# High parts of more output chunks during attention, and tiles 0 and 1 ahead of tiles 2 and 3 at two layer boundaries

## The chip, the cores and the metric

The kernel runs on one core of a Trainium2 chip. The metric is the device time of one execution in microseconds; the median of several executions is given. The core's engines are named as in the profile: PE (TensorE, with PEld for its weight loads), DVE (VectorE), ACT (ScalarE), POOL (GpSimd) and SP (SyncE, which here only issues transfers).

## What is computed

Two layers of a causal decoder on 512 tokens of width 1024, in float32. Each layer is a mixer and a SwiGLU feed-forward network (hidden width 2816), each wrapped in two RMS norms:

```python
for layer in range(2):
    hn = rms_norm(x, norm_mix_pre[layer])
    m = even_mixer(hn, ...) if layer == 0 else odd_mixer(hn, ...)
    x = x + rms_norm(m, norm_mix_post[layer])
    hn = rms_norm(x, norm_ffn_pre[layer])
    x = x + rms_norm(swiglu(hn, ffn_w_in[layer], ffn_w_out[layer]), norm_ffn_post[layer])
```

The even mixer has four retention heads and four block-sparse attention heads (MOBA; with 512 tokens and blocks of 256, every past block is selected), the odd mixer eight heads of softmax attention with a forget-gate bias (FOX). Every mixer ends with an output projection of 1024 by 1024.

## The kernel before

**Exact products from halves.** Matrix products are made with three matmuls in a reduced float format: high times high, high times low and low times high (`exact`, L1455 to L1457). So each weight chunk (128 by 1024) that SP loads into a ring of 8 places (`w_raw`, with `w_hi` and `w_lo`) is split in two: ACT copies the high half (`high(c)`, L567), then POOL subtracts to get the low half (`low(c)`, L442). Both wait by counting semaphores, and POOL makes the lows of a stage strictly in order of the chunks. A place comes free when PE has counted `chunk_used`. Activations are split in the same way: `turned_high` (ACT, L632) and `turned_low` (DVE, L997).

**Output projections.** The output projection and the second feed-forward product use a Strassen-like scheme of 7 block products. The 14 chunks of an output projection are called OUT0 to OUT0 + 13 in layer 0 and OUT1 to OUT1 + 13 in layer 1; product n uses chunks 2n and 2n + 1 and covers two of the four tiles of 128 tokens at a time. `project_out` exists on PE (the products), DVE (`merge`, L1078, adds their results) and ACT (the highs). The sums of heads that some products need are formed on DVE during attention (`head_sums`, L1055 to L1063) and split by ACT (`side_highs`, L702) and DVE (`side_lows`, L1070).

**Attention.** Scores, softmax, transposes and value products go through a software pipeline of steps n = 0, 1, 2, ..., one unit (a head and a tile of queries) a step, written on PE, DVE and ACT in the same order: DVE adds the bias and finds the maximum (L1112), ACT takes the exponential (L723), DVE normalizes (L1120, L1123), PE transposes (L1731), ACT copies the transposes out (`probs_t`, L734), PE multiplies by the values (L1748). A dictionary says what else an engine does after step n; on ACT that is where `high` of an output chunk can stand. Before the change ACT makes the highs of chunks up to OUT0 + 3 before or during layer 0's attention, and up to OUT1 + 5 in layer 1; the rest follow in `project_out`.

**Boundaries.** Between two stages stands `boundary(b)`, b = 0 to 4, written for POOL, ACT and DVE; boundaries 1 and 3 follow the two output projections and come ahead of the feed-forward networks. For each tile t of 128 tokens the chain is: squares of the two halves of the projection's result (ACT, `half_squares` L593 and `sum_post_squares` L611), the reciprocal root (POOL, `post_rstds` L475, L476), scaling and adding to x (DVE, `half_scale` L959, `post_scale` L966, `post` L976), squares of the new x (ACT, `sum_pre_squares` L627), their reciprocal root (POOL, `pre_rstds` L462, L463), the normed rows (DVE, `pre` L991), eight transposes (PE, `turn` L1494), and the two splits. In between, ACT and POOL make the highs and lows of the next stage's first four chunks, `c0` to `c0 + 3`. Every engine does all this in the order in which it is written; each `wait_ge` holds back all that stands behind it on its engine. The function `own` makes an engine wait for its own instruction.

After the boundary PE runs `first_columns`: the first three chunks are multiplied by tiles 0 and 1 (the first halves, 256 columns), with the transposes of tiles 2 and 3 in between, and then by tiles 2 and 3 (the second halves).

## Time and profile before

| what | value |
| --- | --- |
| median of 3 runs | 1187.13 us |
| lowest and highest run | 1187.09 and 1188.12 us |
| the profiled execution | 1187.56 us |
| its span, from the first to the last instruction | 1185.5 us |
| PE busy | 1161.1 us (98%) |
| DVE busy | 712.2 us (60%) |
| ACT busy | 474.4 us (40%) |
| POOL busy | 508.3 us (43%) |
| mean granted TensorE clock | 0.995 |

The profile is of one execution. Its times are microseconds from the first instruction, unless they are marked as ns. In a timeline a row is one instruction or several alike in a row (x8): its start, its duration, the engine, the line of the kernel, what it writes and reads, and in brackets how long the engine was idle before it and which instruction released it. Rows of neighbouring instructions of one engine can overlap by about 0.1 us.

### The profile page before, as it was taken

To read this page: it belongs to the slowest core of one execution; us is meant where nothing else is said; L and a number is where in the kernel's file an instruction comes from. 1 tells how busy PE (TensorE), PEld (TensorE's weight loads), DVE (VectorE), ACT (ScalarE), POOL (GpSimd) and SP (SyncE) were. 2 spreads that over 40 slices of the span, in tenths; PEclk is the share of its full clock that TensorE was granted. 3 is DMA by queue.
4 is the path that set the end of the run, shared out by engine and by line. 5 is a ranking of instruction groups with operands and counts; after the bars stand their busy time and mean duration, and the time that the engine had idled before them with its cause. 6 is when DMAs were issued, how large, how long until landed. Compare 5 with 4: busy or idle time off the path is not lost.

```text
span 1185.5 us, 14108 instructions
## 1 busy us (share of the span) xinstructions
PE 1161.1 (98%) x5386; PEld 957.4 (81%) x5386; DVE 712.2 (60%) x939; ACT 474.4 (40%) x737; POOL 508.3 (43%) x282
## 2 busy tenths in 40 slices
PE   8999999979999999999999999999999999999998
PEld 6888886778888888888888888677988888888886
DVE  3786358464565566577455845876365546656673
ACT  5211347554233222175554333665523222225642
POOL 5745541676444454300467443009744445440004
PEclk9999999989999999999999999999999999999999
DMA  7899702626887332366664243025478843235663
GB/s 273 300 329 336 242 9 72 196 89 227 310 286 274 126 104 88 97 185 194 194 269 135 93 153 104 26 71 196 150 257 287 301 175 106 88 97 151 194 195 118
DMA packets 73460, 210.40 MB, mean 177 GB/s; under 512 B 5523, under 2 KB 5779, under 8 KB 73024
## 3 DMA queue, kind: packets, MB, share of 16 engines
q1 hardware_dynamic: 69496, 196.45, 49.7%
q10 hardware_dynamic: 3912, 13.27, 3.3%
q8 instruction: 31, 0.51, 0.2%
q14 instruction: 21, 0.17, 0.0%
HBM read 176.12 MB, written 34.89 MB: 178 GB/s over the span
## 4 chain that ended last, share of the span: by engine, by line
PE 73%; DVE 2%; ACT 1%; DMA 1%; issue 1%; POOL 1%; DVEq 0%; POOLq 0%; ACTq 0%
PE ps L1455 24%; PE ps L1457 24%; PE ps L1456 24%; DMA w_raw<-weights 1%; PE ps L1748 1%; PE ps L1713 1%; PE ps L1494 0%; POOL w_lo L442 0%; DVE x L976 0%; PE ps L1731 0%; DVE h_lo L997 0%; DVE ps L1112 0%; DVE work L1123 0%; DVE gate_x L991 0%; ACT h_hi L690 0%
## 5 line engine op out<-in xcount | busy, mean ns | idle before, releaser
L442 POOL TENSOR_TENSOR w_lo<-w_raw,w_hi 128x1024 fp32r<-128x1024 f32 (+1 forms) x191 | 463.3, 2437 | 624.7 <-ACT w_hi L567 623.0
L1455 PE MATMUL ps<-h_hi,w_hi 128*128 128x512 f32 (+1 forms) x1008 | 385.4, 382 | 7.5 <-DVE h_lo L997 7.5
L567 ACT ACTIVATE w_hi<-w_raw 128x1024 fp32r<-128x1024 f32 x252 | 257.1, 1032 | 328.1 <-DMA w_raw<-weights 210.5
L1457 PE MATMUL ps<-h_hi,w_lo 128*128 128x512 f32 (+1 forms) x1008 | 383.8, 381 | 0.0
L1456 PE MATMUL ps<-h_lo,w_hi 128*128 128x512 f32 (+1 forms) x1008 | 383.7, 381 | 0.0
L1455 PEld LDWEIGHTS ps<-h_hi,w_hi 128*128 128x128 f32 x1008 | 191.5, 190 | 43.7 <-DVE h_lo L997 8.0
L1456 PEld LDWEIGHTS ps<-h_lo,w_hi 128*128 128x128 f32 x1008 | 191.4, 190 | 35.7 <-issue 0.2
L1457 PEld LDWEIGHTS ps<-h_hi,w_lo 128*128 128x128 f32 x1008 | 191.4, 190 | 35.5
L1156 DVE TENSOR_TENSOR prod<-work,ps 128x512 f32<-128x512 f32 x44 | 30.3, 688 | 192.7 <-ACT work L755 192.7
L1457 PE MATMUL ps<-w_hi,prod_r 128*128 128x512 f32 x308 | 119.8, 389 | 0.0
L755 ACT ACTIVATE work<-ps 128x512 f32<-128x512 f32 x44 | 26.3, 598 | 219.7 <-PE ps L1457 219.7
L1182 DVE TENSOR_TENSOR w_lo<-w_raw,w_hi 128x1024 fp32r<-128x1024 f32 (+1 forms) x60 | 65.4, 1132 | 32.2 <-ACT w_hi L567 32.2
L1455 PE MATMUL ps<-w_hi,h_hi 128*128 128x512 f32 x208 | 82.4, 396 | 0.1
L1457 PE MATMUL ps<-w_hi,h_lo 128*128 128x512 f32 x208 | 81.1, 390 | 0.0
L1456 PE MATMUL ps<-w_lo,h_hi 128*128 128x512 f32 x208 | 81.0, 389 | 0.0
L1137 DVE TENSOR_TENSOR stage<-stage 128x512 f32<-128x512 f32 x30 | 70.7, 2357 | 1.0
L1455 PE MATMUL ps<-w_hi,prod_r 128*128 128x512 f32 x176 | 68.6, 390 | 0.0
L1456 PE MATMUL ps<-w_lo,prod_r 128*128 128x512 f32 x176 | 68.5, 389 | 0.0
L1457 PEld LDWEIGHTS ps<-w_hi,prod_r 128*128 128x128 f32 x308 | 57.8, 188 | 12.0
L1146 DVE TENSOR_TENSOR prod<-prod 128x256 f32<-128x256 f32 x22 | 48.8, 2220 | 0.0
L1455 PEld LDWEIGHTS ps<-w_hi,h_hi 128*128 128x128 f32 x208 | 39.1, 188 | 9.1 <-POOL w_lo L442 1.0
L1457 PEld LDWEIGHTS ps<-w_hi,h_lo 128*128 128x128 f32 x208 | 39.0, 188 | 8.3
(171 smaller groups left out, 1386.7 us busy)
## 6 DMA issues: line engine op xcount, KB each, us to landing
w_raw<-weights SPq DMA_DIRECT2D x140, 512.0 KB, 3.4
stage<-fold_w SPq DMA_DIRECT2D x22, 1024.0 KB, 8.3
fold_t<-stage SPq DMA_DIRECT2D x22, 1024.0 KB, 5.4
w_raw<-fold_t SPq DMA_DIRECT2D x40, 512.0 KB, 4.2
w_raw<-fold_w SPq DMA_DIRECT2D x30, 512.0 KB, 4.1
stage<-fold_o SPq DMA_DIRECT2D x8, 1024.0 KB, 8.0
fold_ot<-stage SPq DMA_DIRECT2D x8, 1024.0 KB, 5.2
w_raw<-fold_ot SPq DMA_DIRECT2D x16, 512.0 KB, 3.9
```

The lines of the kernel that those rows point to most:

```text
L442: nc.gpsimd.tensor_tensor(w_lo[:, c % RING, 0:n], w_raw[:, c % RING, 0:n], w_hi[:, c % RING, 0:n].bitcast(F32), ALU.subtract).then_inc(lo_ ...
L567: nc.scalar.activation(w_hi[:, c % RING, 0:n], w_raw[:, c % RING, 0:n], ACT.Copy).then_inc(hi_done, 1)
L755: nc.scalar.activation(work[:, p % 2, :], ps[:, 2 * p if p < 2 else 1 + 4 * (p % 2), :], ACT.Silu).then_inc(silu_done, 1)
L1137: own(nc.vector.tensor_tensor(w12, w22, w12, ALU.subtract))
L1146: own(nc.vector.tensor_tensor(a21, a11, a21, ALU.subtract))
L1156: nc.vector.tensor_tensor(prod[:, p // FH:p // FH + 4:3, p % FH, :], halves_of(work[:, p % 2, :], 2 * P), halves_of(ps[:, up_bank, :], 2 * ...
L1182: nc.vector.tensor_tensor(w_lo[:, c % RING, 0:n], w_raw[:, c % RING, 0:n], w_hi[:, c % RING, 0:n].bitcast(F32), ALU.subtract).then_inc(vec ...
L1455: mm(to, held[0], moved[0], start=start, stop=False, skip_group_check=more)
L1456: mm(to, held[0], moved[1], start=False, stop=False, skip_group_check=more)
L1457: return mm(to, held[1], moved[0], start=False, stop=stop, skip_group_check=more)
L1713: last = mm(ps[:, bank, 0:(i + 1) * P], q[:, h, cols(i)], k[:, h, 0:(i + 1) * P], start=True, stop=True)
L1748: last = mm(ps[:, 5 + 2 * (hd % 2), j * P:SEQ], v[:, j, h * HEAD:(h + 1) * HEAD], probs_t[:, h % 2, j, j * P:SEQ], start=j == 0, stop=j == ...
```

## The change

Four things change. The semaphore `first_row` is new.

1. ACT makes more highs during attention: OUT0 + 4 to OUT0 + 7 after steps 8, 13, 18 and 20 of layer 0's, OUT1 + 6 and OUT1 + 7 after steps 14 and 24 of layer 1's. `project_out` on ACT starts with OUT0 + 8 and OUT1 + 8.
2. Product 4 of the output projection is made for its first tile with both chunks and then for its second tile, instead of chunk by chunk; PE counts `first_row` after the first. DVE merges, scales and adds tile 0 as soon as that is there.
3. At boundaries 1 and 3 POOL, ACT and DVE take tiles 0 and 1 through both norms and the splits before the later steps of tiles 2 and 3. DVE's part of the boundary is no longer called on its own (the two calls are taken out) and now stands at the end of `project_out`, among the last merges.
4. In `first_columns` PE makes the transposes of tiles 2 and 3 both after the second chunk; before, those of tile 2 stood after the first chunk and those of tile 3 after the second.

Boundary 2 keeps its order.

```diff
@@ POOL, boundary @@
                     half_eps(b, 0, 2)
-                else:
-                    half_eps(b)
+                    post_rstds(b, 0)
+                    low(c0)
+                    post_rstds(b, 1)
+                    pre_rstds(b, 0)
+                    pre_rstds(b, 1)
+                    low(c0 + 1)
+                    half_eps(b, 2, 4)
+                    post_rstds(b, 2)
+                    post_rstds(b, 3)
+                    low(c0 + 2)
+                    pre_rstds(b, 2)
+                    pre_rstds(b, 3)
+                    low(c0 + 3)
+                    return
+                half_eps(b)
                 post_rstds(b, 0)
                 post_rstds(b, 1)
                 if b < 4:
                     low(c0)
                     pre_rstds(b, 0)
                     pre_rstds(b, 1)
-                    if b in (1, 3):
-                        half_eps(b, 2, 4)
                     low(c0 + 1)
...
@@ ACT, sum_post_squares @@
 
-                if b == 4 or t == 1:
+                if b == 4 or t == 1 or (t == 3 and b != 2):
                     act.wait_ge(post_summed, q)
...
@@ ACT, sum_pre_squares @@
                 if b:
-                    act.wait_ge(post_summed, q - 2 if t == 0 else q - 3)
+                    act.wait_ge(post_summed, q - 2 if t == 0 or (t == 2 and b != 2) else q - 3)
                 if b in (1, 3) and t == 2:
                     act.wait_ge(half_summed, 4 * b)
-                if t == 1 or (t and not b):
+                if t == 1 or (t and not b) or (t == 3 and b != 2):
                     act.wait_ge(pre_summed, q)
...
@@ ACT, boundary @@
                     sums(0, True, False)
+                    if b != 2:
+                        high(c0)
                     sums(1, True, False)
-                    high(c0)
+                    if b == 2:
+                        high(c0)
                     sums(0, False, True)
                     sums(1, False, True)
-                    if b in (1, 3):
-                        half_squares(b, (2, 3))
                     high(c0 + 1)
                     turned_high(b, 0)
-                    sums(2, True, False)
-                    high(c0 + 2)
-                    turned_high(b, 1)
-                    sums(2, False, True)
-                    sums(3, True, False)
-                    high(c0 + 3)
-                    sums(3, False, True)
+                    if b != 2:
+                        half_squares(b, (2, 3))
+                        turned_high(b, 1)
+                        sums(2, True, False)
+                        high(c0 + 2)
+                        sums(3, True, False)
+                        high(c0 + 3)
+                        sums(2, False, True)
+                        sums(3, False, True)
+                    else:
+                        sums(2, True, False)
+                        high(c0 + 2)
+                        turned_high(b, 1)
+                        sums(2, False, True)
+                        sums(3, True, False)
+                        high(c0 + 3)
+                        sums(3, False, True)
                     turned_high(b, 2)
...
@@ ACT, layer 0 @@
                 5: lambda: head_high(RET_PLACE[1]), 6: lambda: copy_moba_v(3),
-                11: lambda: head_high(RET_PLACE[2]), 15: lambda: head_high(RET_PLACE[3]), 17: load_gains})
-            project_out(0, OUT0, OUT0 + 4)
+                11: lambda: head_high(RET_PLACE[2]), 15: lambda: head_high(RET_PLACE[3]), 17: load_gains,
+                8: lambda: high(OUT0 + 4), 13: lambda: high(OUT0 + 5), 18: lambda: high(OUT0 + 6), 20: lambda: high(OUT0 + 7)})
+            project_out(0, OUT0, OUT0 + 8)
             boundary(1)
...
@@ ACT, layer 1 @@
 
-            attention(FOX, TILES * MOBA, FOX_PLACE, FOX_BANKS, {5: lambda: high(OUT1 + 5)})
+            attention(FOX, TILES * MOBA, FOX_PLACE, FOX_BANKS, {
+                5: lambda: high(OUT1 + 5), 14: lambda: high(OUT1 + 6), 24: lambda: high(OUT1 + 7)})
             act.dma_start(gain_pre[:], norms[3, 0].partition_broadcast(P)).then_inc(gain_pre_landed, 16)
-            project_out(1, OUT1, OUT1 + 6)
+            project_out(1, OUT1, OUT1 + 8)
             boundary(3)
...
@@ DVE, post and post_add @@
 
+                post_scale(b, t)
+                post_add(b, t)
+
+            def post_add(b, t):
+
                 q = 4 * (b - 1) + t
-                post_scale(b, t)
                 vec.wait_ge(half_scaled, q + 1)
...
@@ DVE, boundary @@
                     return
-                if b == 2:
-                    post(b, 0)
-                    post(b, 1)
+                post(b, 0)
+                post(b, 1)
                 pre(b, 0)
                 pre(b, 1)
-                if b != 2:
-                    half_scale(b, (2, 3))
                 turned_low(b, 0)
...
@@ DVE, project_out @@
                 half_scale(b, (0, 1))
-                for t in range(2):
-                    vec.wait_ge(chunk_used, c0 + 10)
-                    merge(ps[:, 2 * t, :], 2 * t, work[:, t, :])
-                post(b, 0)
+                vec.wait_ge(first_row, layer + 1)
+                merge(ps[:, 0, :], 0, work[:, 0, :])
+                post_scale(b, 0)
+                vec.wait_ge(chunk_used, c0 + 10)
+                merge(ps[:, 2, :], 2, work[:, 1, :])
+                post_add(b, 0)
                 post(b, 1)
+                pre(b, 0)
                 for t in range(2):
                     vec.wait_ge(chunk_used, c0 + 12)
                     merge(ps[:, 5 + 2 * t, :], 5 + 2 * t, work[:, t, :])
+                pre(b, 1)
+                turned_low(b, 0)
+                half_scale(b, (2, 3))
+                turned_low(b, 1)
+                post(b, 2)
+                post(b, 3)
+                pre(b, 2)
+                pre(b, 3)
+                turned_low(b, 2)
+                turned_low(b, 3)
 
...
@@ PE, first_columns @@
                 for i in range(n):
-                    if i == (1 if b else AHEAD - 1):
+                    if i == (n - 1 if b else AHEAD - 1):
                         turn(b, 2)
...
@@ PE, project_out @@
                 pe.wait_ge(merged, seen + 4)
-                product(4)
+                for i in range(2):
+                    last = out_part(layer, 4, i, (0,))
+                last.then_inc(first_row, 1)
+                for i in range(2):
+                    out_part(layer, 4, i, (1,)).then_inc(chunk_used, 1)
                 pe.wait_ge(merged, seen + 6)
```

## Rows read from the trace of the kernel before

**Rows 1.** The profile's page, part 1: busy us, share of the span, instructions.

```profile
PE 1161.1 (98%) x5386; PEld 957.4 (81%) x5386; DVE 712.2 (60%) x939; ACT 474.4 (40%) x737; POOL 508.3 (43%) x282
```

**Rows 2.** Timeline of PE at boundary 1: start us, us, instruction, [idle before, releaser].

```profile
248.13 1.09 PE L1494 MATMUL ps<-ident,out_rows 128*128 128x128 f32 x8 [2.06 <-DVE out_rows L991]
...
255.75 0.58 PE L1455 MATMUL ps<-h_hi,w_hi 128*128 128x256 f32 x1 [4.26 <-DVE h_lo L997]
...
268.83 0.28 PE L1455 MATMUL ps<-h_hi,w_hi 128*128 128x256 f32 x1
```

**Rows 3.** Timeline of PE at boundary 3.

```profile
824.80 1.04 PE L1494 MATMUL ps<-ident,out_rows 128*128 128x128 f32 x8
...
827.06 1.04 PE L1494 MATMUL ps<-ident,out_rows 128*128 128x128 f32 x8
...
831.34 0.39 PE L1455 MATMUL ps<-h_hi,w_hi 128*128 128x256 f32 x1 [3.25 <-DVE h_lo L997]
...
839.57 1.03 PE L1494 MATMUL ps<-ident,out_rows 128*128 128x128 f32 x8
...
843.31 0.28 PE L1455 MATMUL ps<-h_hi,w_hi 128*128 128x256 f32 x1
```

**Rows 4.** Windows, boundary 3: busy us (count) of five engines, granted clock, DMA.

```profile
830.00:835.00 5.00, 3.66 (x18) 3.66 (x19) 3.86 (x5) 2.78 (x5) 4.47 (x6) 0.67 0.00 0
```

**Rows 5.** Timeline of POOL ahead of boundary 1.

```profile
217.38 23.73 POOL L442 TENSOR_TENSOR w_lo<-w_raw,w_hi 128x1024 fp32r<-128x1024 f32 x10 [29.86 <-ACT w_hi L567]
```

**Rows 6.** Lines by form, 804 to 845 us: count, busy us, mean ns, idle before.

```profile
L442 POOL TENSOR_TENSOR w_lo<-w_raw,w_hi 128x1024 fp32r<-128x1024 f32 x11 | 26.3, 2411 | 5.8 <-ACT w_hi L567 5.8
...
L991 DVE SCALAR_TENSOR_TENSOR out_rows<-x,rstd_pre,gain_pre 128x1024 f32<-128x1024 f32 x4 | 5.1, 1283 | 4.0 <-POOL rstd_pre L463 3.2 <-issue 0.8
...
L997 DVE TENSOR_TENSOR h_lo<-ps,h_hi 128x1024 fp32r<-128x1024 f32 x4 | 4.9, 1220 | 1.5 <-ACT h_hi L632 1.5
...
L632 ACT ACTIVATE h_hi<-ps 128x1024 fp32r<-128x1024 f32 x4 | 4.1, 1026 | 3.5 <-PE ps L1494 3.4
...
L611 ACT ACTIVATE squares<-ps 128x512 bf16<-128x512 f32 x4 | 2.4, 596 | 4.2 <-DVE ps L1078 4.0
...
L463 POOL TENSOR_TENSOR rstd_pre<-sum_pre,minus_half 128x1 f32<-128x1 f32 x4 | 2.2, 549 | 0.3
```

**Rows 7.** Timeline of POOL and DVE, three meetings of the two.

```profile
407.11 2.40 POOL L442 TENSOR_TENSOR w_lo<-w_raw,w_hi 128x1024 fp32r<-128x1024 f32 x1 [0.27 <-ACT w_hi L567]
...
407.16 2.63 DVE L1147 TENSOR_TENSOR prod<-prod 128x256 f32<-128x256 f32 x1
...
418.05 0.43 DVE L1147 TENSOR_TENSOR prod<-prod 128x256 f32<-128x256 f32 x1
...
418.07 2.66 POOL L442 TENSOR_TENSOR w_lo<-w_raw,w_hi 128x1024 fp32r<-128x1024 f32 x1 [0.35 <-ACT w_hi L567]
...
822.37 1.28 DVE L991 SCALAR_TENSOR_TENSOR out_rows<-x,rstd_pre,gain_pre 128x1024 f32<-128x1024 f32 x1
...
822.52 1.17 POOL L462 TENSOR_SCALAR sum_pre<-sum_pre 128x1 f32<-128x1 f32 x1 [0.51 <-ACT squares L627]
```

**Rows 8.** Timeline of ACT, DVE and PE in layer 0's attention.

```profile
201.94 0.56 ACT L723 ACTIVATE ps<-ps,minus_max 128x384 f32<-128x384 f32 x1
...
203.11 0.43 DVE L1061 TENSOR_TENSOR side_raw<-side_raw,head_raw 128x256 f32<-128x256 f32 x1
...
204.14 2.17 PE L1748 MATMUL ps<-probs_t,moba_v 128*128 128x512 f32 x6 [0.80 <-DVE side_raw L1063]
```

**Rows 9.** Timeline of ACT and POOL in layer 1's attention, one chunk.

```profile
740.12 1.06 ACT L567 ACTIVATE w_hi<-w_raw 128x1024 fp32r<-128x1024 f32 x1
...
741.25 2.39 POOL L442 TENSOR_TENSOR w_lo<-w_raw,w_hi 128x1024 fp32r<-128x1024 f32 x1 [9.82 <-ACT w_hi L567]
```

**Rows 10.** Timeline of ACT in layer 1's attention, steps 16 and 26.

```profile
759.50 0.66 ACT L723 ACTIVATE ps<-ps,minus_max 128x512 f32<-128x512 f32 x1 [0.33 <-DVE minus_max L1112]
...
775.78 0.56 ACT L723 ACTIVATE ps<-ps,minus_max 128x384 f32<-128x384 f32 x1 [0.99 <-DVE minus_max L1112]
```

More of the change, by code:

```diff
@@ L331, in build @@
         sides_done, side_hi, side_ready = sem("sides_done"), sem("side_hi"), sem("side_ready")
-        first_copied, merged = sem("first_copied"), sem("merged")
+        first_copied, merged, first_row = sem("first_copied"), sem("merged"), sem("first_row")
         vec_step, act_step, pool_step = sem("vec_step"), sem("act_step"), sem("pool_step")
@@ L1343, in _ @@
             project_out(0, OUT0)
-            boundary(1)
             ffn(0)
@@ L1431, in _ @@
             project_out(1, OUT1)
-            boundary(3)
             ffn(1)
```

## The prediction

> **What bounds the kernel now.** I read the page's busy shares first: PE is busy 98% of the span [rows 1], so time can only be won or lost where PE waits or runs slowly. PE's timeline around the two boundaries that the change touches shows both. At boundary 1 PE waits 2.06 us for the normed rows of tile 0 and, after the transposes of tiles 0 and 1, 4.26 us for the low half of tile 1; the second halves of its first three column chunks begin at 268.83 [rows 2]. At boundary 3 there is one wait of 3.25 us, and the second halves begin at 843.31 [rows 3]. The two stretches are the same program 578.88 us apart (the products of the output projection run on PE without a break ahead of both), so I put both on boundary 3's clock: boundary 1's mark is 268.83 + 578.88 = 847.71. After the 3.25 us wait the granted clock was 0.67 over 830 to 835 [rows 4]: about 3.3 us at the lower level (1.2 GHz), which costs half of that, 1.65 us. After the 2.06 us wait PE went on at 2.4 GHz.
>
> Why boundary 1 waits longer shows on POOL: it runs ten low halves without a break from 217.38 to 241.11 [rows 5], and only then the first rstd. At boundary 3, where one chunk more had been done ahead, POOL is free in time.
>
> **The change, part by part.**
>
> *High halves during attention, effect on the boundaries.* With four lows gone from the chain of ten, POOL ends its lows 9.6 us earlier than 241.11 (2.41 each [rows 6]), near 231.5, or a little later if the landing of the last chunk sets it. Boundary 1 then runs like boundary 3; its 2.06 us wait goes. This is the gain. At boundary 3 POOL wasn't late, so nothing is won there by it.
>
> *Tiles 0 and 1 first.* The first two transposes stay where PE reaches them: the second ends at 827.06 + 1.04 = 828.1 [rows 3]. ACT ends the high split of tile 0 at 824.80 + 1.04 + 1.03 = 826.9 [rows 3, 6], does only the two half squares (0.75 each) to about 828.35, then the split of tile 1 (1.03) to 829.35; DVE's low split (1.22) ends at 830.58 [rows 6], as post(2) no longer stands ahead of it. PE starts its column chunks near 830.63 instead of 831.34: 0.7 earlier.
>
> *Tiles 2 and 3 after that.* This is a longer chain than before, and PE now does both transposes ahead of its third chunk. ACT from there: squares of tile 2 (0.7 with its read), a high (1.05 [rows 9]), squares of tile 3 (0.7), to 831.5. POOL: rstd of tile 3 (about 0.9 with the add ahead of it) to 832.45, low(c0+2) for 2.41 to 834.85, the two pre-rstd steps of tile 2 to 835.7 (0.55 is the power) [rows 6]. DVE's normed rows of tile 2 (1.28) take 835.77 to 837.05. POOL's next small step meets them: the same small step that followed such a DVE instruction by 0.15 us took 1.17 us and ended with it [rows 7]. So the rstd of tile 3 is there at about 837.75. In the new order low(c0+3) stands right behind it, with its high half long made, so it starts about 0.1 us before DVE is released for the normed rows of tile 3.
>
> That tie decides. POOL's low reads two SBUF tensors, and so do DVE's normed rows. In rows 7 a DVE instruction with two SBUF inputs that began 0.05 us after a low took 2.63 us, while the same line took 0.43 when it began 0.02 ahead of a low, and the low 2.66. The form L991 itself is shown only in the other role, holding POOL up. So its wait here is bounded by 0 and a whole low, 2.41; I take the upper end, as a lead of 0.1 is beyond the 0.05 of the row. Then low(c0+3) runs to 840.15, the normed rows end 1.1 later (the held row ended 0.28 after the low, 0.15 less than its own 0.43; 1.28 less 0.15) at 841.25, the last transposes start at 841.3, and from them to the second halves it is 843.31 - 839.57 = 3.74 [rows 3]: 845.04. Against boundary 3's 843.31 that is 1.73 later; against boundary 1's 847.71 it is 2.67 earlier. Without the wait both are 2.1 better: 0.37 earlier and 4.77 earlier.
>
> The Trainium skill's page "SBUF — State Buffer", section "SBUF: two separate sides", says that the port pair which VectorE and GpSimd share is an exclusive lock: whichever starts first, a GpSimd operation or a VectorE operation with two SBUF inputs, has it for its whole instruction. By that rule the normed rows wait for the whole low, as I have taken it; without it, 4.2 us of the sum would be gone, and the forecast with it. The rows of this trace agree for tensor-tensor forms and show no case of the normed rows waiting.
>
> *The same tie in layer 0's attention.* POOL's low started 1.13 after its high half began on ACT [rows 9]. High(OUT0+5) takes the place of the ACT instruction at 201.94, so its low starts at about 203.07. DVE's L1061 stands at 203.11 [rows 8]; it has two SBUF inputs, and PE's value products at 204.14 already wait 0.80 us for the sum behind it (L1063). The lead is 0.03 to 0.05 us, between the 0.05 that made DVE wait and the order in which it didn't [rows 7]; both chains start from the same DVE instruction, so delays ahead of it shift both. Bounds: 0 and 2.2 (2.41 less 0.04 and 0.15). I take 2.2, the nearer row. If DVE comes first, its L1070 waits instead, and PE has the value products (over 2.17 us) and more before it needs what is behind that; I put 0.4 on it.
>
> *The other highs cost ACT time where ACT, DVE and PE release each other in turn.* At step 14 of layer 1 a high's 1.06 [rows 9] meets 0.33 of idle ACT time before the next but one exponential [rows 10]: 0.7, less some overlap of neighbouring ACT instructions: 0.6 (bounds 0 and 1.06). Step 8 of layer 0 is the same case with a little more idle time: 0.5 (the same bounds). Steps 18 and 20 of layer 0 lie in ACT's wait for the last head and cost nothing; without that cover they would delay the last head's split by up to 2.1, and PE's whole product 1, which needs only earlier heads, lies between that split and the product that needs it. Step 24 of layer 1 has 0.99 idle behind it [rows 10], so the exponential isn't late, only a copy that PE's transposes wait for: 0.3 (0 to 1.06). Their lows meet no two-input DVE instruction while they run.
>
> *Nothing:* the product in two rows does the same matmuls in another order; its first chunk is freed some matmuls later, and what SP loads into that place is the third column chunk, needed after all the steps above. DVE's new wait for the first row stands ahead of the merge of tile 0; behind it are only that tile's scale and add and the later merges. They, and the normed rows of tile 1, which may wait for low(c0+1) in the same way, lie under PE's products 5 and 6; if the normed rows of tile 1 came after 827.06, the second transposes would be late by the difference.
>
> *The sum*, on the profiled execution's 1187.56 us (span 1185.5; the median of the runs shown is 0.43 lower): layer 0 attention 0.5 + 2.2, boundary 1 -2.67, layer 1 attention 0.6 + 0.3, boundary 3 +1.73: +2.66, so 1190.2. Then the clock. New PE waits are 3.0 us in attention (0.8 + 2.2), 2.5 before the column chunks, and up to 3.4 before the last transposes (two chunks of just under 3 each end at 836.5 at 2.4 GHz, and tile 2's transposes take 0.8 from 837.1). Rows 2 and 3 show 2.06 without a drop and 3.25 with one, at 1.65. Three such places bound it by 0 and 5.0; I take one drop, rounded down because a drop at the column chunks is hidden behind the wait for tile 3: 1.5. That gives 1191.7 on this execution's scale, 1191.3 on the median's.
>
> **The rivals.**
>
> *DVE comes first at 203.11, the boundary wait stays:* 2.66 - 2.2 + 0.4 = +0.9, with the clock 0 to 1.65: 1188.0 to 1189.7 on the median's scale. For it: the lead is no more than 0.05. Against: the nearest row.
>
> *The normed rows of tile 3 don't wait for low(c0+3)* (the end that isn't slower). Place: DVE L991 for tile 3 at both boundaries; price 2.1 each; it decides if DVE's instruction gets in ahead of the low, or if this form isn't held at all. 2.66 - 4.2 = -1.5: 1185.6, with a drop in attention up to 1187.2. For it: no row shows L991 held. Against: rows 7.
>
> *Neither wait:* -1.5 - 1.8 = -3.3: 1183.8. This is what the change would give if POOL's lows were free.
>
> *The change doesn't do what it says:* if chunks OUT0+4 to 7 landed too late, POOL would end as before. POOL stood idle for 29.86 us ahead of its ten lows, released by ACT's high and not by a transfer [rows 5], so I give it almost nothing.
>
> **How the numbers follow.** Both waits 0.57 (1189.8 to 1194.7); DVE first in attention 0.20; no boundary wait 0.11; neither 0.07; anything else 0.05. 0.2%, 2.4 us, is about what a measurement here can tell: slower starts at 1189.5, faster ends at 1184.8. Slower: 0.55 of the first, 0.08 of the second, 0.02 of the rest, 0.65. Same: 0.02, 0.12, 0.10, 0.02 and 0.02, 0.28. Faster: 0.05 of neither and 0.02, 0.07. The range from 1185.5 to 1194.5 leaves out most of "neither" and the ends; the likeliest case alone is 1189.8 to 1194.5.
>
> **What would show it.** In the profile after: POOL's lows before boundary 1 end by 234 and PE's 2.06 us wait there is gone (right), or POOL is busy to 241 (wrong). L991 for tile 3 takes about 3.5 us instead of 1.28 at both boundaries, and PE waits about 3 us ahead of the last transposes; if all eight take 1.28, the main term is wrong. L1061 of the first upper head in layer 0 takes about 2.6 us and the value products behind it wait about 3 us; if it takes 0.43, the second rival holds. The exponentials behind the new highs start 0.3 to 0.6 late. The granted clock falls for about 3.4 us behind one of the new waits. A PE wait anywhere else, or a chunk landing late, would be something that I haven't seen.

## The result and the profile after

The changed kernel takes 1193.53 us (median of 5, 1192.03 to 1194.85) where the kernel before takes 1187.28: 1.0052 times, 95% interval [1.0041, 1.0063]. It is slower by 0.52%, with a range forecast of 1185.5 to 1194.5 and a likeliest time of 1191.3. The profiled execution is the one of 1193.53 us, its span 1191.5.

The page's busy line of PE hides it, as the change is made of waits and of a lower clock (compare [rows 1]):

```profile
PE 1162.9 (98%) x5386; PEld 958.4 (80%) x5386; DVE 723.3 (61%) x939; ACT 474.2 (40%) x737; POOL 505.6 (42%) x282
```

To see where the time went I follow five matmuls that both kernels make, one behind each stage. How much later each stands in the kernel after is called its shift. PE's timeline of before, and then of after:

```profile
240.01 0.39 PE L1456 MATMUL ps<-w_lo,side_r 128*128 128x512 f32 x1
...
277.70 0.40 PE L1456 MATMUL ps<-h_lo,w_hi 128*128 128x512 f32 x1
...
740.06 0.39 PE L1456 MATMUL ps<-h_lo,w_hi 128*128 128x512 f32 x1
...
815.05 0.39 PE L1457 MATMUL ps<-w_hi,h_lo 128*128 128x512 f32 x1
...
852.19 0.40 PE L1456 MATMUL ps<-h_lo,w_hi 128*128 128x512 f32 x1
```

```profile
243.79 0.39 PE L1492 MATMUL ps<-w_lo,side_r 128*128 128x512 f32 x1
...
281.24 0.40 PE L1492 MATMUL ps<-h_lo,w_hi 128*128 128x512 f32 x1
...
743.58 0.39 PE L1492 MATMUL ps<-h_lo,w_hi 128*128 128x512 f32 x1
...
819.53 0.39 PE L1493 MATMUL ps<-w_hi,h_lo 128*128 128x512 f32 x1
...
858.11 0.40 PE L1492 MATMUL ps<-h_lo,w_hi 128*128 128x512 f32 x1
```

The differences are 3.78 us behind layer 0's attention, 3.54 behind boundary 1, 3.52 ahead of layer 1's attention, 4.48 behind it and 5.92 behind boundary 3. So attention costs 3.78 and 0.96, boundary 1 gives back 0.24, and boundary 3 costs 1.44.

The three places on PE (timeline of after: the value products in attention, the column chunks, the last transposes and the second halves of boundary 1, then those of boundary 3; compare [rows 2, 3, 8]):

```profile
206.68 4.08 PE L1788 MATMUL ps<-probs_t,moba_v 128*128 128x512 f32 x8 [2.02 <-DVE side_raw L1088]
...
255.43 0.38 PE L1491 MATMUL ps<-h_hi,w_hi 128*128 128x256 f32 x1 [2.45 <-DVE h_lo L1025]
...
265.86 1.97 PE L1530 MATMUL ps<-ident,out_rows 128*128 128x128 f32 x8 [2.98 <-DVE out_rows L1019]
...
272.37 0.28 PE L1491 MATMUL ps<-h_hi,w_hi 128*128 128x256 f32 x1
...
835.02 0.56 PE L1491 MATMUL ps<-h_hi,w_hi 128*128 128x256 f32 x1 [2.45 <-DVE h_lo L1025]
...
845.43 1.09 PE L1530 MATMUL ps<-ident,out_rows 128*128 128x128 f32 x8 [2.02 <-DVE out_rows L1019]
...
849.24 0.28 PE L1491 MATMUL ps<-h_hi,w_hi 128*128 128x256 f32 x1
```

The waits ahead of the column chunks became shorter (4.26 and 3.25 before). Those ahead of the value products (0.80 before) and of the last transposes are the new ones. What held DVE shows when POOL's and DVE's timelines are laid side by side. In each of the three pairs a low half of POOL starts first, by 0.02, 0.12 and 0.12 us, and the instruction of DVE with two inputs in SBUF that follows ends only 0.27 to 1.08 us behind the low half's end:

```profile
203.46 2.34 POOL L442 TENSOR_TENSOR w_lo<-w_raw,w_hi 128x1024 fp32r<-128x1024 f32 x1 [7.58 <-ACT w_hi L578]
...
203.48 2.59 DVE L1086 TENSOR_TENSOR side_raw<-side_raw,head_raw 128x256 f32<-128x256 f32 x1
...
262.38 2.35 POOL L442 TENSOR_TENSOR w_lo<-w_raw,w_hi 128x1024 fp32r<-128x1024 f32 x1
...
262.50 3.30 DVE L1019 SCALAR_TENSOR_TENSOR out_rows<-x,rstd_pre,gain_pre 128x1024 f32<-128x1024 f32 x1 [0.77 <-POOL rstd_pre L463]
...
841.94 2.36 POOL L442 TENSOR_TENSOR w_lo<-w_raw,w_hi 128x1024 fp32r<-128x1024 f32 x1
...
842.06 3.32 DVE L1019 SCALAR_TENSOR_TENSOR out_rows<-x,rstd_pre,gain_pre 128x1024 f32<-128x1024 f32 x1 [0.78 <-POOL rstd_pre L463]
```

L1086 is L1061 of the kernel before, 0.43 us there [rows 8]; L1019 is its L991, 1.28 us [rows 6].

POOL did get ahead, by less than forecast. Its chain of low halves ended at 237.74 in place of 241.11:

```profile
223.45 14.29 POOL L442 TENSOR_TENSOR w_lo<-w_raw,w_hi 128x1024 fp32r<-128x1024 f32 x6 [2.53 <-ACT w_hi L578]
```

The windows show the clock behind the waits (granted clock third from the end). It was at its lower level (1.2 GHz) for part of each stretch:

```profile
205.00:210.00 5.00, 3.32 (x6) 1.75 (x7) 4.56 (x12) 2.62 (x8) 0.80 (x1) 0.70 0.01 2
...
265.00:270.00 5.00, 4.14 (x20) 4.14 (x21) 3.02 (x3) 2.13 (x3) 0.09 (x1) 0.51 0.21 54
...
270.00:275.00 5.00, 5.00 (x36) 5.00 (x36) 0.15 (x1) 3.96 (x4) 5.00 (x3) 0.81 0.46 156
...
835.00:840.00 5.00, 4.98 (x29) 4.98 (x30) 3.75 (x5) 3.89 (x8) 4.03 (x6) 0.66 0.02 5
```

The kernel before had such stretches too: [rows 4] at boundary 3, and at boundary 1, behind its wait of 4.26 us, two more windows:

```profile
255.00:260.00 5.00, 4.25 (x20) 4.25 (x21) 3.86 (x4) 2.38 (x5) 4.47 (x6) 0.50 0.00 0
...
260.00:265.00 5.00, 5.00 (x38) 5.00 (x38) 2.52 (x3) 2.18 (x3) 1.53 (x3) 0.83 0.02 5
```

At boundary 1 the lower clock took about as much before as after (with 5 us times what the granted clock lacks to 1, these two windows lose 3.35 us to it, and those of 265 to 275 in the kernel after 3.40), and PE's waits add up to 6.32 us before (2.06 and 4.26) and 5.78 after (2.45, 0.35 and 2.98). So the boundary gives back little.

### The profile page after: what moved, and what is told of

Its sections match the earlier page's. It is cut to its first block and busy times, and to the rows that moved or that the text cites. A ratio compares the mean times of both kernels' runs of the same rounds, so it can differ in the third digit from the quotient of the medians.

```text
span 1191.5 us, 14112 instructions
## 1 busy us (share of the span) xinstructions
PE 1162.9 (98%) x5386; PEld 958.4 (80%) x5386; DVE 723.3 (61%) x939; ACT 474.2 (40%) x737; POOL 505.6 (42%) x282
## 5 line engine op out<-in xcount | busy, mean ns | idle before, releaser
L1175 DVE TENSOR_TENSOR stage<-stage 128x512 f32<-128x512 f32 x30 | 66.6, 2219 | 1.0
```

The costliest lines, as they stand in the source:

```text
L1175: own(nc.vector.tensor_tensor(w12, w22, w12, ALU.subtract))
```

## The experiments

Line numbers of these kernels lie up to six from those of after, or of before where a kernel is made from that one. The medians are of 5 to 11 executions. Every kernel was timed beside the kernel before (medians 1186.99 to 1187.68 us there), and the ratio is to that; it isn't exactly the quotient of the two medians. Stage costs are changes of the shift against the kernel before, in each kernel's profiled execution, between the five matmuls above (layer 0's attention from 190.4 us on, since executions differ by up to 0.56 us ahead of it). They are of one execution each, which needn't be the median one.

| kernel | median us | ratio, 95% interval | attention 0 | boundary 1 | between | attention 1 | boundary 3 |
|---|---|---|---|---|---|---|---|
| after | 1193.53 | 1.0052 [1.0041, 1.0063] | 3.77 | -0.24 | -0.02 | 0.96 | 1.44 |
| rows before low | 1186.47 | 0.9997 [0.9988, 1.0006] | 3.70 | -4.96 | -0.46 | 0.94 | -0.61 |
| low after sums | 1191.15 | 1.0038 [1.0024, 1.0051] | -0.10 | -0.22 | -0.46 | 0.95 | 1.46 |
| order alone | 1191.27 | 1.0041 [1.0027, 1.0055] | -0.02 | 2.36 | -0.44 | 0.00 | 2.29 |
| highs alone | 1188.35 | 1.0009 [1.0000, 1.0018] | 3.66 | -4.37 | 0.38 | 0.92 | 1.16 |
| both waits | 1186.42 | 0.9990 [0.9981, 0.9999] | -0.08 | -2.27 | 0.08 | 0.95 | -0.59 |
| sum first | 1190.00 | 1.0035 [1.0021, 1.0049] | 0.99 | -2.96 | -0.19 | 0.95 | 1.44 |
| highs, low after sums | 1186.83 | 0.9994 [0.9985, 1.0003] | 0.23 | -2.13 | -0.16 | 0.94 | 1.14 |
| late highs | 1186.76 | 0.9996 [0.9987, 1.0005] | -0.09 | -2.11 | 0.07 | 0.01 | 1.36 |
| both, earlier | 1182.97 | 0.9961 [0.9948, 0.9975] | -0.09 | -4.99 | -0.23 | 0.98 | -0.58 |
| all | 1181.89 | 0.9951 [0.9938, 0.9965] | -0.11 | -4.99 | -0.10 | 0.00 | -0.58 |
| old order, all | 1184.31 | 0.9972 [0.9962, 0.9983] | -0.08 | -3.25 | -0.26 | 0.05 | 0.12 |
| turns earlier | 1179.05 | 0.9935 [0.9922, 0.9949] | -0.09 | -6.33 | -0.36 | 0.00 | -1.93 |

**Rows before low.** The low half of c0+3 waits for DVE.

```diff
                     pre_rstds(b, 3)
+                    pool.wait_ge(normed, 4 * b + 4)
                     low(c0 + 3)
```

> The kernel after, with one wait more: at boundaries 1 and 3 POOL starts the low half of the fourth column chunk (c0+3) only when DVE has written the normed rows of tile 3. Theory (the low half holds DVE's normed rows of tile 3): L1019 for tile 3 falls from 3.30 us to 1.28 at both boundaries, the last transposes start about 2.0 us sooner, and PE's waits ahead of them fall from 2.98 and 2.02 to about 1.0 and 0. That is 4.0 us, 1189.5, and up to 2.8 us more if the low clock behind the 2.98 us wait of boundary 1 goes with it, down to 1186.7. Rival (the later last transposes come from the order itself, the longer chain of squares, rstds and adds for tiles 2 and 3): PE's waits ahead of the last transposes stay and the time stays within 0.2% of 1193.5.

It takes 7.1 us less than after. The normed rows of tile 3 take 1.28 us, the last transposes of boundary 1 start 1.97 sooner, their wait is 0.96, and the clock stays up behind it (timeline and windows of this kernel):

```profile
262.55 1.28 DVE L1020 SCALAR_TENSOR_TENSOR out_rows<-x,rstd_pre,gain_pre 128x1024 f32<-128x1024 f32 x1 [0.77 <-POOL rstd_pre L463]
...
263.89 1.10 PE L1531 MATMUL ps<-ident,out_rows 128*128 128x128 f32 x8 [0.96 <-DVE out_rows L1020]
...
255.00:260.00 5.00, 4.52 (x37) 4.52 (x38) 4.21 (x5) 3.89 (x7) 4.04 (x7) 1.00 0.03 7
...
265.00:270.00 5.00, 5.00 (x44) 5.00 (x44) 1.47 (x2) 4.96 (x6) 4.24 (x3) 1.00 0.53 210
```

Of the 4.7 us at boundary 1, 2.0 are the held instruction and 2.7 the clock behind it (from the last transposes to the second halves 3.80 us in place of 6.51); boundary 3 gives 2.05 with a stretch at the lower clock as long as after's. The order itself did not make the last transposes late: at boundary 3 they start at 838.26 with a shift of -0.65, so 0.66 sooner than in the kernel before ([rows 3]).

**Low after sums.** The low half of OUT0+5 waits until the sums of the last head are split, more than 12 us later.

```diff
-            lows(OUT0 + 3, FIN0)
+            lows(OUT0 + 3, OUT0 + 5)
+            pool.wait_ge(out_ready, sums_of_heads(KT - 1))
+            lows(OUT0 + 5, FIN0)
```

> The kernel after, with one wait more: in layer 0's attention POOL starts the low half of OUT0+5 only when the sides of the last head are all split, about 12 us later, in a stretch in which POOL was idle. Theory (this low half, 0.02 us ahead of DVE's L1086, holds DVE): L1086 falls from 2.59 us to 0.43, PE's value products start some 2.0 us sooner (0.55 behind the kernel before in place of 2.54), and the stretch at the lower clock behind the wait, worth 1.3 us, goes too: 3.3 us, 1190.2 (1191.5 if the clock still falls). Rival (what delays PE here is the high half on ACT, which pushes an exponential and a copy of probabilities back by a microsecond): the value products stay where they are, and the time stays within 0.2% of 1193.5.

The held line takes 0.42 (L1088 in this kernel), the value products start at 204.68 in place of 206.68, and attention costs -0.10 in place of 3.77:

```profile
203.65 0.42 DVE L1088 TENSOR_TENSOR side_raw<-side_raw,head_raw 128x256 f32<-128x256 f32 x1
...
204.68 2.40 PE L1790 MATMUL ps<-probs_t,moba_v 128*128 128x512 f32 x8
```

The high half on ACT isn't what delayed PE by 2 us; what the high halves cost by themselves is given back by the end of attention. In the profiled execution (1189.50, the lowest of five) all of it reaches the end; the median of 1191.15 is only 2.4 below after's. What the other executions lost no profile shows.

**Order alone, highs alone.** The change in two halves: the first keeps the ACT tables of before (`project_out(0, OUT0, OUT0 + 4)`, `project_out(1, OUT1, OUT1 + 6)`), the second adds to the kernel before nothing but the new entries of these tables.

> The kernel after without the new high halves in attention (layer 0's ACT table and layer 1's as before; project_out starts at OUT0+4 and OUT1+6), so the new order of both boundaries alone. Theory: attention costs nothing, POOL's chain of ten low halves runs to 241 us as before, the normed rows of tile 3 are held at both boundaries; column chunks at boundary 1 start about where they did before, the stretch from there to the second halves takes some 16 us in place of 13.1, boundary 3 loses 1.3: some 3.5 + 1.3 us over the kernel before, 1192.1 (1189.5 to 1193.5). Rival (the new order is a gain that the attention's costs hide): at or below the kernel before, 1187.3 or less.

> The kernel before with the new high halves in attention alone, the order of the boundaries as before. Theory: layer 0's attention costs 3.9 us (the held L1086 and the clock behind it), layer 1's 1.0, boundary 1 gains about 4.4 because POOL ends its low halves 8 us sooner and boundary 1 then runs like boundary 3 of the kernel before, boundary 3 nothing: +0.5, 1187.8 (1186 to 1190), L991 taking 1.28 us each time at both boundaries for tile 3. Rival (the highs bring nothing at boundary 1, or the cost of the kernel after lies in them): 1191 or more.

Both medians lie in the ranges of the theory, 4.3 and 1.4 us over the kernel before; together 5.6, against 6.25 for both halves at once. With the highs alone the normed rows take 1.28 to 1.29 us at both boundaries, and boundary 1 gains the 4.4 us that the prediction read from the two boundaries of the kernel before. With the order alone two of its four normed rows at boundary 1, those of tiles 1 and 3, take 3.36 and 3.35. The shares came out less well: the order alone lost 2.36 and 2.29 where 3.5 and 1.3 were expected, and the highs alone lost 1.16 at boundary 3 where nothing was. PE's wait there is 3.24 us as before, but the lower clock lasted longer (granted clock 0.61 and 0.71 over 830 to 840, before 0.67 and 0.99).

**Both waits.** The waits of the first two experiments together.

> The kernel after with both waits of the two runs before this: at boundaries 1 and 3 the low half of c0+3 behind the normed rows of tile 3, and in layer 0's attention the low half of OUT0+5 behind the split sides of the last head. Theory (the shared pair at both places, and the low clock behind the waits): the gains add, 6.8 at the boundaries (7.1 measured alone) and 3.3 in attention (2.4 measured alone): 1183 to 1184, below the kernel before by 0.25 to 0.35%. Rival (they buy the same time twice, since a stretch saved in attention turns into a wait at boundary 1): no better than the first of the two alone, 1186.5.

The theory failed, and the rival has the time: 1186.42, no better than the first wait alone. Attention gave its 3.8 us back, and boundary 1 lost 2.7 of it against the first run. POOL's chain, held to the last head of attention, ran from 218.05 to 239.31 without a break; DVE's normed rows of tile 1 came late, were held themselves by the low half of c0+1, and PE got a new wait ahead of the second transposes, which the late PE of the kernel after had hidden:

```profile
218.05 21.26 POOL L442 TENSOR_TENSOR w_lo<-w_raw,w_hi 128x1024 fp32r<-128x1024 f32 x9 [22.15 <-DVE side_r L1098]
...
247.39 3.37 DVE L1022 SCALAR_TENSOR_TENSOR out_rows<-x,rstd_pre,gain_pre 128x1024 f32<-128x1024 f32 x1
...
250.81 1.09 PE L1533 MATMUL ps<-ident,out_rows 128*128 128x128 f32 x8 [2.00 <-DVE out_rows L1022]
```

**Sum first.** DVE comes first by a hair: the wait is for L1086 alone.

```diff
-            lows(OUT0 + 3, FIN0)
+            lows(OUT0 + 3, OUT0 + 5)
+            pool.wait_ge(head_summed, sums_of_heads(KH) - 1)
+            lows(OUT0 + 5, FIN0)
```

> The kernel after, with one wait more: in layer 0's attention POOL starts the low half of OUT0+5 only when DVE's L1086 of that head is done, so that DVE is first by a hair in place of POOL. Theory, with the prediction's second rival: L1086 takes 0.43, the value products start about 2.0 us sooner without a low clock behind them, the two-input L1095 of the same head is held for about 2 us in its place, and that costs PE 0.4 at most, since PE has the value products to do: 3 us less, about 1190.2. Rival (whatever of DVE the low half meets, PE pays): the time stays within 0.2% of 1193.5.

It takes 1190.00 (the five executions lie from 1188.28, the profiled one, to 1192.93). L1086, now L1088, is done when the low half starts, and the low half passes the hold on to the next instruction of the same head with two inputs in SBUF, L1097 here:

```profile
204.32 2.35 POOL L442 TENSOR_TENSOR w_lo<-w_raw,w_hi 128x1024 fp32r<-128x1024 f32 x1 [8.12 <-DVE side_raw L1088]
...
204.62 2.33 DVE L1097 TENSOR_TENSOR side_r<-side_raw,side_r 128x256 fp32r<-128x256 f32 x1
```

PE pays 1.1 us for that by the end of attention (0.99, and -0.10 with the low half out of the way): more than the 0.4 of the prediction, and less than the 3.8 of the kernel after.

**Highs, low after sums; late highs.** The first is the kernel before with the highs and the wait for the last head, the second the kernel with both waits. So both carry the same late chain on POOL. The second adds, in layer 1's attention, steps 29 and 34 in place of 14 and 24, with a wait for the last head there too.

> The kernel before with the new high halves in attention, the order of the boundaries as before, and the low half of OUT0+5 behind the split sides of the last head. Theory: 2.4 to 3.3 us less than the high halves alone (1188.35): 1185.0 to 1186.0; against the version with the new order and both waits it tells what the new order is worth once its low half no longer holds DVE: 1 to 3 us. Rival (the new order is worth nothing): this one is as fast as that one or faster.

> The version with both waits, and in layer 1's attention the high halves of OUT1+6 and OUT1+7 at steps 29 and 34 in place of 14 and 24, where ACT waits 2.04 us and 1.66 us in the kernel before, with their low halves on POOL behind the split sides of the last head (at step 29 the low half would begin within 0.05 us of a two-input DVE instruction). Theory (the high halves at steps 14 and 24 cost ACT's chain 1.0 us together): 1.0 us less than with both waits alone, 1182 to 1183. Rival (those steps cost nothing, or the later ones cost as much): the same within 0.3 us.

In the first, PE waited 0.30 us for normed rows and 4.26 for the column chunks' split; with the wait set earlier (below, the old order) these are 0 and 3.26. The second won its 1.0 us in attention, as the table shows, and lost 1.9 at boundary 3, where POOL's chain was now late as well (814.6 us; 810.7 with both waits alone): a new wait of 0.86 us ahead of the second transposes, and longer at the lower clock behind it (granted clock 0.50 over 830 to 835, with both waits alone 0.66). So both medians missed what was expected (1186.83, not 1185 to 1186; 1186.76, not 1182 to 1183) and tell nothing of either question; the stages do.

**Both, earlier; all; old order.** The wait of the first run at c0+3 stays in the first two; those in attention are set to the split of the lower heads, some 13 us sooner. "All" adds the wait of c0+1 and steps 29 and 33; "old order" is the kernel before with the highs and the waits in attention.

```diff
-            lows(OUT0 + 3, FIN0)
+            lows(OUT0 + 3, OUT0 + 5)
+            pool.wait_ge(out_ready, sums_of_heads(KH - 1))
+            lows(OUT0 + 5, FIN0)
...
+                    pool.wait_ge(normed, 4 * b + 2)
                     low(c0 + 1)
...
-            lows(V1 + AHEAD, FIN1)
+            lows(V1 + AHEAD, OUT1 + 6)
+            pool.wait_ge(out_ready, sums_of_heads(KT + KH - 1))
+            lows(OUT1 + 6, FIN1)
...
-                5: lambda: high(OUT1 + 5), 14: lambda: high(OUT1 + 6), 24: lambda: high(OUT1 + 7)})
+                5: lambda: high(OUT1 + 5), 29: lambda: high(OUT1 + 6), 33: lambda: high(OUT1 + 7)})
```

> The version with both waits, but with the low half of OUT0+5 behind the split sides of the lower heads alone (right behind the held instruction's head), about 13 us sooner than in the run with both waits, so that POOL's chain of low halves ahead of boundary 1 isn't late again. In the run with both waits that chain ran without a break to 239.3 us and the second transposes of boundary 1 got a new wait of 2.00 us. Theory (that wait was of my own making, and the gains of the two places are separate): no wait ahead of the second transposes, attention 0.5 us behind the kernel before at most, 3 us below 1186.5: 1183.0 to 1184.0. Rival (the gains are the same time bought twice: what attention gives back, boundary 1 takes): 1186 to 1187 again.

> The same, and the low half of c0+1 behind the normed rows of tile 1 at boundaries 1 and 3, and in layer 1's attention the high halves of OUT1+6 and OUT1+7 at steps 29 and 33 in place of 14 and 24, the first one's low half behind the split sides of the lower heads. Theory: the normed rows of tile 1 take 1.28 in place of 3.38, which gives nothing while PE comes later anyway; layer 1's attention costs 0 to 0.2 in place of 1.0, and unlike in the run with late high halves boundary 3 doesn't take it back, since POOL's chain isn't held to the last head: 1.0 us below the other version of this call, 1182 to 1183. Rival (steps 14 and 24 were free): the same time as the other within 0.3 us.

> The order of the boundaries as in the kernel before, with the new high halves, those of layer 1's attention at steps 29 and 33, and the low halves of OUT0+5 and OUT1+6 behind the split sides of the lower heads. Theory: attention costs 0.5 and 0 to 0.2, boundary 1 gains 4.0 as with the high halves alone, boundary 3 nothing: 1183.7 by the sum, 1183.5 to 1185.5 with the clock. Against the version with everything it tells what the order of the boundaries is worth by itself when no low half holds DVE: by the first run 0.7 us at boundary 3 and about 1.4 at boundary 1, so 1 to 2 us slower than that one. Rival (the new order is worth nothing): equal to it within 0.5 us.

They take 1182.97, 1181.89 and 1184.31, all three in the expected ranges or within 0.2 us of them. The gains of the two places are separate once POOL isn't made late; the wait of c0+1 gives nothing by itself (-4.99 and -0.58 at the boundaries with and without it); layer 1's highs cost 0.98 us at steps 14 and 24 and nothing at 29 and 33; and the new order is worth 2.4 us once no low half holds DVE: 0.70 at boundary 3, and 1.74 at boundary 1, where the old order also ran longer at the lower clock (0.65 and 0.66 over 250 to 260, with everything 0.66 and 0.99).

**Turns earlier.** From that version, on PE:

```diff
                 last.then_inc(y_done, 1)
-                out_part(layer, 6, 0, (1,)).then_inc(chunk_used, 1)
                 turn(b, 0)
-                out_part(layer, 6, 1, (1,)).then_inc(chunk_used, 1)
+                out_part(layer, 6, 0, (1,)).then_inc(chunk_used, 1)
                 turn(b, 1)
+                out_part(layer, 6, 1, (1,)).then_inc(chunk_used, 1)
```

> The version with everything, and on PE the transposes of tiles 0 and 1 one block of the last product sooner each: those of tile 0 ahead of the first chunk's block of the second row, those of tile 1 ahead of the second chunk's. Every version so far, the kernel before too, has the last transposes of this pair right ahead of the column chunks, and PE then waits 2.4 us for their split, with the clock down behind it. In the version with everything the normed rows are there at 242.3 and 244.7 us, and the transposes would start at 244.6 and 246.8. Theory: from the second transposes to the split it is 3.5 us, of which PE now fills 1.4 with a block: the wait falls to 1.2 at both boundaries, 2.4 us in all, 1179.5, and if the clock stays up behind the shorter wait up to 3.4 us more, 1176. Rival (the chain of tiles 2 and 3 doesn't move with it, and PE waits the 1.2 us ahead of the last transposes): 1181.9 within 0.5 us.

It takes 1179.05, 0.65% below the kernel before. In the version with everything, PE waited 2.44 us ahead of the column chunks, and ran them in part at the lower clock (the last row of PE is the first matmul behind the last transposes):

```profile
251.69 0.58 PE L1497 MATMUL ps<-h_hi,w_hi 128*128 128x256 f32 x1 [2.44 <-DVE h_lo L1031]
...
260.91 0.36 PE L1497 MATMUL ps<-h_hi,w_hi 128*128 128x256 f32 x1
...
250.00:255.00 5.00, 3.31 (x15) 3.31 (x16) 4.82 (x6) 4.52 (x9) 3.17 (x5) 0.66 0.21 79
```

Now the second transposes start at 246.69 (248.21 with everything), the wait is 1.06, and the clock stays up at both boundaries:

```profile
246.69 1.04 PE L1536 MATMUL ps<-ident,out_rows 128*128 128x128 f32 x8
...
250.17 0.39 PE L1497 MATMUL ps<-h_hi,w_hi 128*128 128x256 f32 x1 [1.06 <-DVE h_lo L1031]
...
259.41 0.36 PE L1497 MATMUL ps<-h_hi,w_hi 128*128 128x256 f32 x1
...
250.00:255.00 5.00, 4.83 (x40) 4.83 (x41) 3.90 (x5) 3.89 (x7) 4.12 (x6) 1.00 0.34 108
...
825.00:830.00 5.00, 4.47 (x37) 4.03 (x35) 3.14 (x3) 1.79 (x5) 3.80 (x5) 1.00 0.01 3
```

The first part of the theory holds: the wait falls by 1.38 us, and the column chunks start 1.36 us sooner at each boundary (at boundary 1 251.69 less 250.17, less the 0.16 by which the shifts ahead of it differ). That is all of the gain of 1.34 and 1.35 in the table. The clock, the theory's extra, gave nothing: from the start of the column chunks to the first matmul behind the last transposes it is 9.22 us with the lower clock (251.69 to 260.91) and 9.24 without (250.17 to 259.41). At the full clock PE waits there instead, 0.32 and 0.96 us for the normed rows of tiles 2 and 3. The run with the rows before the low half shows the same: full clock, 9.26 us. The rival was right in these waits, and wrong in that the chain of tiles 2 and 3 didn't move: it moved with the second transposes (the normed rows of tile 3 start at 257.22, with everything at 258.72).

## Why the prediction was right, and where it was not

**Layer 0's attention.** The step-8 high was put at 0.5 and cost 0.37 (PE's transposes at 196.04 came at 196.41); the tie at 2.2 cost 2.17 (204.14 to 206.68, less 0.37). All of the step-8 cost was given back by the end of attention once the tie was gone (-0.09). The lead was 0.02 us, not the 0.03 to 0.05 worked out, and POOL still came first: the upper bound was the right choice, but with a lead below all that the working gave, and in that it was luck. The rival's price for the other outcome, 0.4, was too low: 1.1.

**The boundaries.** The column chunks began as forecast: 835.02 is 830.63 and the shift of 4.48, less 0.1. The normed rows of tile 3 were held at both boundaries, 3.30 and 3.32 us in place of the 3.5 put on them, behind a lead of 0.12 where I had 0.1. The last transposes came 0.34 and 0.35 us sooner than worked out (841.3 on boundary 3's clock is 266.20 at boundary 1 with the shift of 3.78, and 845.78 at boundary 3 with that of 4.48). The normed rows of tile 1 were held as well and took 3.38 us at both, and as forecast that lay under PE's products. This was the main term, and the first experiment shows its cause by taking it away.

The Trainium skill's page "SBUF — State Buffer", section "SBUF: two separate sides", states that the pair of ports shared by VectorE and GpSimd is held for a whole instruction by whichever comes first, the rule that the prediction set beside its upper end. The runs agree for the normed rows too: 3.30 us behind the low half, 1.28 without it. One row that the prediction overlooked, where the normed rows were not held, stands in the last section.

**POOL's chain** was to end by 234 and ended at 237.74. Of that 3.8 is the shift of attention; in the old order with everything, where attention costs nothing, the same chain ended at 233.91. It made no wait on PE, and the 2.06 us wait of [rows 2] went as forecast.

**Layer 1's attention** was put at 0.6 and 0.3, and cost 0.96. The exponential of step 16 came 4.01 later than in [rows 10], so 0.5 more than PE's shift of 3.5 ahead of it; PE's shift behind it was 4.03. That of step 26 came 4.03 later, no later than PE by then, and the rest was lost at PE's wait of 1.02 us for a copy of ACT at 779.91, which left a shift of 4.47:

```profile
763.51 0.68 ACT L745 ACTIVATE ps<-ps,minus_max 128x512 f32<-128x512 f32 x1
...
779.81 0.56 ACT L745 ACTIVATE ps<-ps,minus_max 128x384 f32<-128x384 f32 x1
```

**The step that failed in size is the clock.** I took 1.5 us for all of it. Attention alone took 1.24 (3.78 less 2.54), and at boundary 1 the transposes behind the 2.98 us wait and the matmuls behind them took 6.51 us to the second halves in place of 3.74: 2.77 more. So boundary 1 gave 0.24 and not 2.67. I had counted one drop for three waits, with the argument that one at the column chunks would be hidden. The argument holds (9.22 us with such a drop, 9.24 without, in the last two versions); but the drop at boundary 1 came at the last transposes, where nothing hides it, and lasted about twice as long as that of [rows 4] (the windows lose 3.40 us to it, there 1.65).

**The sum** was +4.16 against 5.97 measured: clock 2.5 too little, the other terms together 0.7 too much.

## What to carry to other kernels

In these runs a low half on GpSimd and an instruction of VectorE with two inputs in SBUF held each other up, and hundredths of a microsecond decided which waited: before work is moved, list what the other engine starts within the same tenth, and if the late one stands on the critical path, give the other a wait. Set that wait to the first event that clears the tie, and not to the last that is convenient: the same cure, with its wait 13 us later, was worth nothing next to the other. And before a drop of the clock is priced, ask whether PE sets the pace behind it: at the last transposes of boundary 1 it cost 2.7 us, at the column chunks nothing, as PE would have waited there for the next rows anyway.

## What the runs showed of the hardware

A lead of 0.02 us of POOL was enough to hold DVE for 2.16 us (2.59 in place of 0.43). An instruction of DVE with one input in PSUM wasn't held: in the kernel after, L1084 ran its 0.41 us in the middle of a low half, and L1086 right behind it, with both inputs in SBUF, was held until the low half was over:

```profile
218.34 2.58 POOL L442 TENSOR_TENSOR w_lo<-w_raw,w_hi 128x1024 fp32r<-128x1024 f32 x1
...
219.19 0.41 DVE L1084 TENSOR_TENSOR side_raw<-ps,head_raw 128x256 f32<-128x256 f32 x1
219.63 1.58 DVE L1086 TENSOR_TENSOR side_raw<-side_raw,head_raw 128x256 f32<-128x256 f32 x1
```

The start in the profile doesn't always tell who holds whom. Near the start of the kernel (and of the kernel before in the same way) a low half began 0.48 us ahead of a normed row instruction; the row instruction took its 1.26 us and the low half 3.99. A copy on DVE was under way when the low half began (L1278, 0.80 us from 14.95); whether that is the reason no run shows:

```profile
15.20 3.99 POOL L442 TENSOR_TENSOR w_lo<-w_raw,w_hi 128x1024 fp32r<-128x1024 f32 x1 [0.18 <-ACT w_hi L578]
...
15.68 1.26 DVE L1019 SCALAR_TENSOR_TENSOR work<-x,rstd_pre,gain_pre 128x1024 f32<-128x1024 f32 x1
```

And the clock isn't settled by the length of the wait alone: behind a wait of 2.45 us ahead of the column chunks it was 1.00 over 255 to 260 with the rows before the low half, and behind 2.44 us it was 0.66 over 250 to 255 in the version with everything. What makes the difference the runs don't show; it stays open.
